# Expert loop of a top-2 MoE layer: gating product and row staging ahead of two weight splits

## The edit

On both engines `stage_xs(e + 1)` moves ahead of the splits of slabs 1 and 2 of the next expert; on VectorE `hidden(e)` moves with it. Nothing is added or removed; waits and the count of every semaphore stay.

```diff
@@ ScalarE, step(e)
                 if 1 <= e <= NE:
                     stage_hid(e - 1)
+                if e < NE - 1:
+                    stage_xs(e + 1)
                 if 1 <= e < NE - 1:
                     split_hi(act, expert_slab(e + 1, 1))
                 if e < NE - 1:
                     split_hi(act, expert_slab(e + 1, 2))
-                    stage_xs(e + 1)
                     split_hi(act, expert_slab(e + 1, 3))
@@ VectorE, step(e)
                 if 1 <= e <= NE:
                     stage_hid(e - 1)
+                if e < NE:
+                    hidden(e)
+                if e < NE - 1:
+                    stage_xs(e + 1)
                 if 1 <= e < NE - 1:
                     split_lo(dve, expert_slab(e + 1, 1))
                 if e < NE - 1:
                     split_lo(dve, expert_slab(e + 1, 2))
-                if e < NE:
-                    hidden(e)
-                if e < NE - 1:
-                    stage_xs(e + 1)
                     split_lo(dve, expert_slab(e + 1, 3))
```

## The computation

```python
xs = t[tok]                       # token rows, sorted by expert
hid = jax.nn.silu(lax.ragged_dot(xs, w_gate, sizes)) * lax.ragged_dot(xs, w_up, sizes)
ys = lax.ragged_dot(hid, w_down, sizes) * ws[:, None].astype(hid.dtype)
out = jnp.zeros_like(t).at[tok].add(ys.astype(t.dtype))
```

## The kernel as it stood

| what | before |
|---|---|
| median of three runs | 1337.33 us |
| the profiled execution: its time / its span | 1338.33 us / 1336.5 us |
| TensorE matmul busy (PE) | 1243.7 us, 93% |
| VectorE busy (DVE) | 887.4 us, 66% |
| ScalarE busy (ACT) | 707.0 us, 53% |
| weight split of ScalarE, L428, one slab | 1.92 us |
| weight split of VectorE, L435, one slab | 2.29 us |
| 1 MB expert slab, issue to landing | 13.9 to 14.3 us |

### Its profile

How to read it: one execution, slowest core, us unless ns; L and a number is a source line. 1 busy time by engine, 2 the same in 40 slices (tenths; PEclk the granted TensorE clock), 3 DMA queues, 4 the chain that set the end, 5 groups by cost and what they waited for, 6 DMA issues and landing times. The chain is left out here.

```text
span 1336.5 us, 17956 instructions
## 1 busy us (share of the span) xinstructions
PE 1243.7 (93%) x6080; PEld 1015.8 (76%) x6083; DVE 887.4 (66%) x1018; ACT 707.0 (53%) x818; POOL 197.4 (15%) x236
## 2 busy tenths in 40 slices
PE   6999999999999999999969999999999999999990
PEld 5877787788787878788847888878777777787770
DVE  5456556586534444365546999888888888888862
ACT  4443333444223322242325788777777777777853
POOL 3200000000110001012240231211111111121112
PEclk9999999999999999999979999999999999999996
DMA  9250213265636464637366999999999999999947
GB/s 325 96 196 36 72 56 102 94 230 186 222 101 208 157 220 126 236 126 249 113 228 218 367 364 397 368 368 355 369 371 364 356 357 358 362 357 358 370 140 261
DMA packets 85359, 328.78 MB, mean 246 GB/s; under 512 B 13465, under 2 KB 14649, under 8 KB 60704
## 3 DMA queue, kind: packets, MB, share of 16 engines
q1 hardware_dynamic: 69536, 299.47, 60.6%
q0 software_dynamic: 15456, 28.21, 8.2%
q10 hardware_dynamic: 288, 0.07, 0.0%
HBM read 286.52 MB, written 57.95 MB: 258 GB/s over the span
## 5 line engine op out<-in xcount | busy, mean ns | idle before, releaser
L447 PE MATMUL pA<-whi,sth 128*128 128x512 f32 (+1 forms) x1152 | 465.6, 404 | 32.2 <-issue 22.8
L449 PE MATMUL pA<-whi,stl 128*128 128x512 f32 (+1 forms) x1152 | 444.6, 386 | 0.0
L448 PE MATMUL pA<-wlo,sth 128*128 128x512 f32 (+1 forms) x1152 | 442.5, 384 | 0.0
L435 DVE TENSOR_TENSOR wlo<-raw,whi 128x2048 fp32r<-128x2048 f32 x120 | 273.4, 2287 | 42.2 <-ACT whi L428 32.1
L447 PEld LDWEIGHTS pA<-whi,sth 128*128 128x128 f32 x1152 | 217.4, 189 | 87.0 <-issue 45.3
L428 ACT ACTIVATE whi<-raw 128x2048 fp32r<-128x2048 f32 x120 | 229.3, 1917 | 49.1 <-DMA raw<-in_expert_w_down_dram 29.8
L449 PEld LDWEIGHTS pA<-whi,stl 128*128 128x128 f32 x1152 | 216.8, 188 | 45.2
L448 PEld LDWEIGHTS pA<-wlo,sth 128*128 128x128 f32 x1152 | 217.5, 189 | 44.0 <-issue 5.7
L435 DVE TENSOR_TENSOR wlo<-arena,whi 128x2048 fp32r<-128x2048 f32 x95 | 216.9, 2288 | 50.8 <-ACT whi L428 46.9
L428 ACT ACTIVATE whi<-arena 128x2048 fp32r<-128x2048 f32 x95 | 182.4, 1921 | 64.0 <-DMA arena<-in_expert_w_up_dram 46.8
L863 ACT ACTIVATE sth<-xgt 128x512 fp32r<-128x512 f32 (+1 forms) x96 | 60.1, 630 | 173.9 <-PE pA L449 151.9
(11 more groups left out here) (201 smaller groups left out, 1199.2 us busy)
## 6 DMA issues: line engine op xcount, KB each, us to landing
arena<-in_expert_w_gate_dram SPq DMA_DIRECT2D x62, 1024.0 KB, 14.1
raw<-in_expert_w_down_dram SPq DMA_DIRECT2D x62, 1024.0 KB, 14.3
raw<-in_expert_w_up_dram SPq DMA_DIRECT2D x33, 1024.0 KB, 13.9
arena<-in_expert_w_up_dram SPq DMA_DIRECT2D x31, 1024.0 KB, 14.3
raw<-in_w_in_dram SPq DMA_DIRECT2D x15, 1024.0 KB, 9.0
arena<-in_x_dram SPq DMA_DIRECT2D x8, 512.0 KB, 3.9
z_d<-arena SPq DMA_DIRECT2D x8, 512.0 KB, 2.7
arena<-z_d SPq DMA_DIRECT2D x8, 512.0 KB, 3.4
```

The costliest lines, as they stand in the source:

```text
L435: nc.vector.tensor_sub(wlo[:, base % SPLIT_SLOTS, :], raw_slots[slot], whi[:, base % SPLIT_SLOTS, :].bitcast(F32)).then_inc(lo_conv, 1)
L447: nc.tensor.matmul(out_ap, hi[:, k, :], wh, start=first, stop=False)
L448: nc.tensor.matmul(out_ap, hi[:, k, :], wl, start=False, stop=False)
L449: return nc.tensor.matmul(out_ap, lo[:, k, :], wh, start=False, stop=last)
```

## On the chip

The edit hardly moved the run time (+0.17%).

| | before | after |
|---|---|---|
| median | 1338.93 us (20 runs, 1336.33 to 1343.24) | 1340.97 us (20 runs, 1338.20 to 1345.33) |
| ratio to before | | 1.0017 (95% interval 1.0010 to 1.0024) |
| profiled execution: time / span | 1338.33 / 1336.5 us | 1338.92 / 1337.1 us |
| transposes of the rows of expert 0 / 6 / 31 begin | 702.63 / 804.33 / 1272.76 us | 702.64 / 808.61 / 1273.69 us |

The change made the kernel slower, by 2 us (1.3 to 3.2 by the interval). The last line of the table, from the chain of waits, tells where to look: both loops begin at the same instant, the changed one is 4.28 us behind six steps later, and 3.35 us of that come back in the 468 us after.

A forecast was written before the change was run, and what follows sets the result against it. The prediction took the DMA engines, busy the whole time, to set the expert loop, with TensorE close behind. TensorE ending nearer to the DMA's end shifts the tail: 1337.3 - 5.3 = 1332.0 us, range 1328.5 to 1337.5.

The forecast's parts named there:

- The gate product waits for the low part of the token rows, not for a slab.: Late step: rows' subtraction, behind slab 2's split, ends at 1261.01 us, before the product at 1261.11; with the change, by 1257.3.
- TensorE starts each step without its 0.9 us.: Expert loop: the wait of some 0.9 us ahead of the first gate product goes, gaining only until TensorE meets the slabs.
- Slab 3 (the second slab of the up product) leaves 6 us of room, so 5 us are gained.: Late step: slab 3 split by about 1263.2 us, first used near 1269.7; TensorE ends up to 6 us nearer the DMA.
- The sum takes off 5.3: Whole kernel: 5 us taken as the gain, written in the sum as 1337.3 - 5.3 = 1332.0 us.
- The splits come later and the loads behind them are issued later, which costs little while several slabs are under way; so the loop's DMA end stays.: Expert loop: splits of slabs 1 and 2 come 3 to 4 us later, still ahead of use; DMA end unchanged.
- The strongest way to the other side: Early stretch: raw slots free up to 4 us later, 0.2 us lost in 30 steps, about 1343 us; slower by over 0.2%: 0.12.

## Afterwards

### Why the prediction was wrong

It said 1332.0 us (1328.5 to 1337.5), faster with a chance of 0.68. The kernel went from 1338.93 to 1340.97 us. Of the 9 us between forecast and time, 1.6 lie in the median before, which was 1337.33 us over the three runs that the forecast had.

**Main cause of the measured outcome.** At the loop's begin the slabs have landed already and TensorE's transposes are what comes late. With the rows' staging moved ahead of the splits, ScalarE and VectorE wait for the transposes with split work at hand (ScalarE stands idle for 5.7 us ahead of the rows' copy in step 0, where it was 3.9 before; VectorE for 9.1 us ahead of the gating product), the raw slots come free later, and the next loads are issued 6.8 and 2.2 us later at a time when the DMA is busy only 0.69 of the time before and 0.59 after. In the first 40 us of the loop 8.7 instead of 10.1 MB arrive. Shown by runs, each against 1339.73 to 1340.48 us for the kernel before beside it: with the new order in the first four steps alone the kernel took 1343.39 us (ratio 1.0034, 1.0020 to 1.0048), in the very first step alone 1344.05 us (1.0026, 1.0016 to 1.0036), and from the fifth step on 1337.80 us (0.9993, 0.9983 to 1.0003). So the loss is made in the first four steps; that it comes through the late loads, and not through the time that VectorE lost, rests on the traces: with the first step alone changed, 0.9 MB were missing after 40 us, and over the next 100 us the DMA was busy for the whole time (share 1.00, 372 GB/s), so that VectorE held back hardly a load any more.

Point by point:

- *The gate product waits for the low part of the token rows, not for a slab.* Right. After the change the rows are ready 2.57 us after the transposes (2.5 forecast), and the gate product follows the down product without a gap; before, TensorE stood still there for about 0.9 us in each late step.
- *TensorE starts each step without its 0.9 us.* It lost this wait and got another: 0.94 us in the step shown, ahead of the down product, for the low part of the hidden rows, which stands behind the split of slab 0 in VectorE's program. I had followed one small operation and not asked what the next one stood behind.
- *Slab 3 (the second slab of the up product) leaves 6 us of room, so 5 us are gained.* (The sum takes off 5.3.) This is the term that failed on the gain's side. Counted from the start of slab 3's split on ScalarE, the gate product begins 2.76 us later before (1013.55 against 1010.79 us) and 0.27 us later after (1017.11 against 1016.84 us): 2.5 us nearer to the loads, not 5 or 6. And the end followed by less than that: with the new order from the fifth step on alone the kernel was 0.9 us faster, not clear of noise. There was more room, behind the other operation. With the staging of the hidden rows also moved ahead of slab 0 the gate product begins 1.6 us before the slab's split (1015.27 against 1016.84 us), 4.3 us nearer than before and 1.8 us nearer than in the changed kernel. That kernel took 1337.35 us, about 4 us less than the changed one and 2 us less than before, with the loss at the begin still in it; the 4 us, known to 2 only, are more than the 1.8 us explain.
- *The splits come later and the loads behind them are issued later, which costs little while several slabs are under way; so the loop's DMA end stays.* This is the step that turned the sign. It was read from two stretches, from 760 us on, with the DMA busy 1.00 of the time. The loop had been taken to begin at about 735 us, but its step 0 begins at 702.63 us. From there to 743 us the DMA is busy 0.69 of the time, there is no queue to hide behind, and I had not looked there.
- *The strongest way to the other side: raw slots free up to 4 us later in the early stretch, the DMA runs thin, 0.2 us in each of 30 steps, 1343 us.* Late slots and a thin DMA queue were right as a mechanism, but place and sum were not: no step from the fifth on costs anything; it is gaps of 3 to 7 us between loads in the first steps that have the new order. That 30 small losses add up to 6 us, when the early steps alone cost 4.6, is luck.

The Trainium skill says in "DMA: Bandwidth & Descriptors", section "Rules for kernel authors", to issue a DMA early, compute, and wait on its semaphore late. The rows here agree as far as issuing early goes: the sync engine issues a load when VectorE has finished a split, so whatever is put ahead of a split is put ahead of a load, and with one load 6.8 us late and the next ones 2.2 us late at the loop's begin the kernel took 3.5 us longer. In "Where 436 GB/s comes from" the same page of the Trainium skill puts the HBM side of a transfer at about 358 GB/s per core. The traces lie a little above that figure, and the measurement decides: with a DMA share of 1.00 the stretches here run at 363 to 374 GB/s, and whatever the order of the program, the 420 us of the loop's later part ran at 362 to 366 GB/s.

What stays open is the exchange rate. After 140 us of the loop the changed kernel is 40 us x (252 - 217) GB/s + 100 us x (374 - 359) GB/s = 1.4 + 1.5 = 2.9 MB behind, 8 us of DMA at 363 GB/s, yet it ends 2 us later; the kernel with the new order from the fifth step on is 1.4 MB behind at that point (252 and 374 against 248 and 362 GB/s) and ends no later. Where the later steps keep the old order, deficit and loss go nearly one for one: with the first step alone changed 1.1 MB or 3.1 us are missing after 140 us and the kernel is 3.5 us slower; with the first four changed 2.0 MB or 5.5 us are missing and it is 4.6 us slower. In the kernels with the new order in the later steps the deficit at that instant is larger than the loss by 3 to 8 us. One reading is that the new order issues loads later within a step, so that the count at a fixed instant falls short by bytes that cost nothing; the gain from standing nearer to the loads goes the same way, and no run parts the two. The runs bound the parts (3.2 to 4.6 us of loss where the new order covers early steps, some 1 to 2 us of gain from the later ones, which is hardly clear of noise) but don't split them to the microsecond.

### What to carry to other kernels

When an operation with a short input is moved ahead of one that frees a load's buffer, look at every stretch of the loop, the filling of the ring above all: where the DMA is not busy, a late release is a late load, and no later step needs to cost anything for the time to grow. An engine that issues in order has to be read as a list: find which operation each wait of the critical engine hangs on, move it, and then ask what the next one stands behind, before any gain is written down. A wait that vanishes from one place and comes up at another with the same 0.9 us doesn't say what the move was worth; the distance from a load's landing to the product did move, by 2.5 us. And an order can be chosen by step: the old one while the ring fills and the new one afterwards took away the whole loss (ratio 0.9993, 0.9983 to 1.0003).

### What the runs showed that had not been expected

- One VectorE split of 2.29 us moved out of idle time in one step of 32 cost 3.5 us of 1340 (1.0026, 1.0016 to 1.0036, so 2.1 to 4.8 us), which may be more than the operation itself.
- TensorE's own stalls in the first steps (4.5 us in three waits) are no measure of the loss: with VectorE's one-time counting of the experts' tiles moved from behind steps 1 to 3 to behind steps 13 to 15 they were gone, and the kernel took 1342.88 us, no less than the changed one.
- This counting work of 2 to 4 us after each of three steps is nearly hidden by the old order (one wait of 0.41 us) but brings TensorE waits of up to 3.0 us in the new one, at the loop's begin and in its middle. The likely reason, read from the program and not tested: in the new order six splits and the counting stand between the rows' staging and the low part of the hidden rows that TensorE waits for, in the old one four.
- With the counting put later, two long stalls in the middle of the loop cost more than their own 2.64 and 3.02 us. The granted clock fell from 1.00 to 0.74 and 0.82 in the 6 us windows that begin with them, and the two steps took 22.2 and 22.6 us, where a step of 17.73 us plus its stall gives 20.4 and 20.8 us.
